# Modulation sums spread over head turns, compression over 128 rows, feed-forward modulation chunks through a scratch slot

## What was changed

- The sums of the chunks 5 to 9 of layer 0 are no longer done a whole chunk at a time; `SUMS_IN_SLOT` says how many pairs of instructions go at the end of each head turn. Chunk 4 is summed later, and the loads' order in `SEQ` follows.
- The compression contracts 128 rows at a time (two tokens by 64 values) in place of 64, for keys and values alike, so each needs 16 matmuls and not 32. The values come out as rows and are copied to their blocks directly, without a transpose.
- The 14 modulation chunks of the feed-forward leave the ring; they are loaded into the two halves of the scratch slot, each half as soon as the sum of the chunk before has read it.
- Some semaphores are merged, and the forgetting attention's transposes share one bank.

```diff
+SUMS_IN_SLOT = (0, 0, 0, 1, 2, 0, 2, 2, 2, 1, 1, 2, 2, 0, 2, 3, 0, 0, 0, 0, 0, 0)
+SUMS = [sum(SUMS_IN_SLOT[:s]) for s in range(NH + 3)]
...
     dve("gate_rows")
-    modulation(4)
     pe("gate_T")
...
+    modulation(4)
+    proj(3)
+    proj(4)
     modulated(*((4,) if l == 0 else (10, 11)))
-    proj(3)
-    modulation(5)
-    proj(4)
...
+        if l == 0:
+            for n in range(SUMS[s], SUMS[s + 1]):
+                c, k = divmod(n, KC // 2)
+                if c and k == 2:
+                    modulated(4 + c)
+                dve("ada_sum", 5 + c, 2 * k)
...
-SEQ = [(0,) + k for k in ADA[:4] + WINS[:2] + ADA[4:5] + WINS[2:3] + ADA[5:6] + WINS[3:4] + ADA[6:7] + WINS[4:5] + ADA[7:8]
-       + WINS[5:6] + ADA[8:9] + WINS[6:] + ADA[9:10] + WOUT]
+SEQ = [(0,) + k for k in ADA[:4] + WINS[:2] + ADA[4:5] + WINS[2:4] + ADA[5:6] + WINS[4:5] + ADA[6:8] + WINS[5:6]
+       + ADA[8:9] + WINS[6:] + ADA[9:10] + WOUT]
...
-for _u in range(7):
-    SEQ += [(0, "ffn", 3 * _u + j) for j in range(3)] + [(l, "ada", c) for l, c in ADA_FFN[2 * _u:2 * _u + 2]]
+SEQ += [(0, "ffn", c) for c in range(21)]
...
+ADA_AFTER = {AT[(0, "ffn", 0)] + 3 * (n // 2) + (5 if n % 2 else 3): n for n in range(len(ADA_FFN))}
...
+            def modulation_load(n):
+
+                l, c = ADA_FFN[n]
+                for i in range(2):
+                    sp.wait_ge(ada_free[i], n + 1)
+                    rows = t["ada_w"][l, 512 * i:512 * i + 512, 512 * c:512 * c + 512]
+                    sp.dma_start(ada_half[i], rows.rearrange("(k p) n -> p k n", p=128)).then_inc(ada_full[i], 16)
+
             for n, (l, kind, c) in enumerate(SEQ):
+                if n - 1 in ADA_AFTER:
+                    modulation_load(ADA_AFTER[n - 1])
...
-                    for j in range(32):
-                        mm(ps[1][0:DH, 0:NCMP], cmpw[DH:128, j, :], cmpx[DH:128, j, :], start=j == 0, stop=j == 31)
-                        last = mm(ps[2][0:NCMP, 0:DH], cmpx[0:DH, j, :], cmpw[0:DH, j, :], start=j == 0, stop=j == 31)
+                    for a in range(2):
+                        for j in range(16):
+                            last = mm(ps[2 - a][0:NCMP, 0:DH], cmpx[:, a, j, :], cmpw[:, a, j, :], start=j == 0, stop=j == 15)
...
             def modulation(j):
 
-                for k in range(0, KC, 2):
-                    ada_sum(*ADA_FFN[j], k)
+                l, c = ADA_FFN[j]
+                a = acc[:, c % 2, :]
+                dve.wait_ge(acc_reduced, 12 * l + c - 1)
+                for i in range(2):
+                    dve.wait_ge(ada_full[i], 16 * (j + 1))
+                    for k in range(4):
+                        w = ada_half[i][:, k, :]
+                        if i == k == 0:
+                            do(TS(a, w, cond[:, 0:1], None, ALU.mult))
+                        else:
+                            ins = STT(a, w, cond[:, 4 * i + k:4 * i + k + 1], a, ALU.mult, ALU.add)
+                            do(ins, acc_ready if (i, k) == (1, 3) else None)
+                    dve.sem_inc(ada_free[i], 1)
```

More of the change, by code:

```diff
@@ L81 @@
 N_B, N_P, N_STICK = count(BKINDS, NH), count(PKINDS, NH), H
+SUMS_IN_SLOT = (0, 0, 0, 1, 2, 0, 2, 2, 2, 1, 1, 2, 2, 0, 2, 3, 0, 0, 0, 0, 0, 0)
+SUMS = [sum(SUMS_IN_SLOT[:s]) for s in range(NH + 3)]
+assert SUMS[-1] == 5 * KC // 2
 def mixer_order(l):
@@ L137, in mixer_order @@
     pe("proj", 6, 0)
-    modulated(*((5,) if l == 0 else ()))
     pe("compress")
     dve("nsa_gates")
-    modulation(6)
     pe("nsa_T")
@@ L148, in mixer_order @@
     fill = [(7, 0), (7, 1), (8, 0), (8, 1), (9, 0), (9, 1), (10, 0), (10, 1), (11, 0), (11, 1), (12,), (13,), (14, 0), (14, 1), (15, 0), (15, 1)]
+    last_sum = NH
     for s in range(NH + 2):
@@ L168, in mixer_order @@
             pe("kv_T")
-            modulated(*((6,) if l == 0 else ()))
             dve("conv", 0)
@@ L176, in mixer_order @@
             act("cmp_exp")
-            modulation(7)
         elif s == 2:
@@ L185, in mixer_order @@
             dve("conv", 3)
-            modulated(*((7,) if l == 0 else ()))
             dve("cmp_take")
-        elif s == 4:
-            modulation(8)
         elif s == 5:
             dve("finish", 0)
-            modulated(*((8,) if l == 0 else ()))
         elif s == 6:
             act("tanh")
+        elif s == 7:
             dve("mqk")
-            modulation(9)
-        elif s == 8:
-            modulated(*((9,) if l == 0 else ()))
         elif s == 9:
@@ L211, in mixer_order @@
             act("rstd", "mlstm")
+        elif s == 14:
             dve("mlstm_end")
@@ L235, in mixer_order @@
             pe("wout", 1, 1, (2,))
+        if l == 0:
[4 more added lines that the diff above has]
+                dve("ada_sum", 5 + c, 2 * k)
+            if SUMS[s] < 5 * KC // 2 == SUMS[s + 1]:
+                last_sum = s
+            if s == last_sum + 1:
+                modulated(9)
     for half, tt in ((0, 0), (1, 0), (0, 1), (1, 1)):
@@ L349, in program @@
         cmp_region = sb("cmp_region", [128, 32 * DH])
-        cmpw = cmp_region[:, :].rearrange("p (j d) -> p j d", d=DH)
+        cmpw = cmp_region[:, :].rearrange("p (a j d) -> p a j d", a=2, d=DH)
         nT = cmp_region[:, 0:4 * S].rearrange("p (v n) -> p v n", n=S)
@@ L381, in program @@
         nqk = spare[:, 1024:1920].rearrange("p (t v d) -> p t v d", t=TT, v=7)
-        cmpx = spare[:, 1920:2400].rearrange("p (j n) -> p j n", n=NCMP)
+        cmpx = spare[:, 1920:2400].rearrange("p (a j n) -> p a j n", a=2, n=NCMP)
         mh = spare[:, 2400:2912].rearrange("p (t h d) -> p t h d", t=TT, h=H)
+        ada_half = [spare[:, 2048 * i:2048 * i + 2048].rearrange("p (k n) -> p k n", n=512) for i in range(2)]
         kvT = sb("cmp_kv_T", [128, S])
@@ L395, in program @@
         kcT = sb("k_cmp_T", [128, NCMP])
-        vpad = sb("v_cmp_T", [DH, H, 32])
         vblk = sb("v_cmp_blocks", [128, H, DH])
@@ L452, in program @@
         x_in = sem("x_in")
-        reverse_in = sem("reverse_in")
         rel_saved = sem("rel_saved")
@@ L460, in program @@
         gate2_in = sem("gate2_in")
-        router_in = sem("router_in")
         out_saved = sem("out_saved")
         ring_full = [sem(f"ring_full{i}") for i in range(RING)]
+        ada_full = [sem(f"ada_full{i}") for i in range(2)]
+        ada_free = [sem(f"ada_free{i}") for i in range(2)]
         ring_free = [sem(f"ring_free{i}") for i in range(RING)]
@@ L502, in program @@
         kcn_ready = sem("kcn_ready")
-        vpad_ready = sem("vpad_ready")
         kv_T = sem("kv_T")
@@ L524, in program @@
         o_free = sem("o_free")
-        mo_tanh = sem("mo_tanh")
         mix_ready = sem("mix_ready")
@@ L609, in side_loads @@
                 sp.dma_start(gate[:, 0, :], t["ada_b"][l:l + 1, 2 * D:3 * D].to_broadcast([128, D])).then_inc(layer_in, 16)
-                sp.dma_start(cmpw[0:DH, :, :], t["nsa_cmp_wk"][l].rearrange("(j d) e -> d j e", d=DH)).then_inc(layer_in, 16)
-                sp.dma_start(cmpw[DH:128, :, :], t["nsa_cmp_wv"][l].rearrange("(j d) e -> d j e", d=DH)).then_inc(layer_in, 16)
+                sp.dma_start(cmpw[:, 0, :, :], t["nsa_cmp_wk"][l].rearrange("(j r) e -> r j e", r=128)).then_inc(layer_in, 16)
+                sp.dma_start(cmpw[:, 1, :, :], t["nsa_cmp_wv"][l].rearrange("(j r) e -> r j e", r=128)).then_inc(layer_in, 16)
+            def modulation_load(n):
[4 more added lines that the diff above has]
+                    sp.dma_start(ada_half[i], rows.rearrange("(k p) n -> p k n", p=128)).then_inc(ada_full[i], 16)
             for n, (l, kind, c) in enumerate(SEQ):
+                if n - 1 in ADA_AFTER:
+                    modulation_load(ADA_AFTER[n - 1])
                 if n == 2:
@@ L618, in _ @@
                     gate_weights(0)
-                    sp.dma_start(reverse, t["reverse"]).then_inc(reverse_in, 16)
+                    sp.dma_start(reverse, t["reverse"]).then_inc(bias_in, 16)
                 if n == PRE:
@@ L634, in _ @@
                 put(n, slot_view(n, w), m[l, :, c0:c0 + w].rearrange("(k p) n -> p k n", p=128))
-            sp.dma_start(rw[:, :, :], t["moe_router_w"][0].rearrange("(k p) n -> p k n", p=128)).then_inc(router_in, 16)
+            sp.dma_start(rw[:, :, :], t["moe_router_w"][0].rearrange("(k p) n -> p k n", p=128)).then_inc(gate_w_in, 16)
             experts = [t[n].rearrange("a e r c -> (a e r) c") for n in ("moe_wg", "moe_wu", "moe_wd")]
@@ L670, in _ @@
             do = Ordered(pool, pool_seq)
-            for a in (vpad[:, :, :], vblk[:, :, :], pc[:, :, :, :]):
+            for a in (vblk[:, :, :], pc[:, :, :, :]):
                 do(nc.gpsimd.memset(a, 0.0))
@@ L764, in tanhs @@
                     do(act.activation(mqkT[:, :, :], conv[:, :, :], ACT.Tanh, scale=0.5), conv_tanh)
-                    do(act.activation(mo[:, :, :], mo[:, :, :], ACT.Tanh, scale=0.5), mo_tanh)
+                    do(act.activation(mo[:, :, :], mo[:, :, :], ACT.Tanh, scale=0.5), conv_tanh)
                     act.preload_act_table_set(LOG_EXP)
```

(40 more changed lines are left out.)

## The program it belongs to

```python
for l in range(DEPTH):
    mod = cond @ ada_w[l] + ada_b[l]
    sh1, sc1, g1, sh2, sc2, g2 = [m[:, None, :] for m in jnp.split(mod, 6, axis=-1)]
    h = rmsnorm(x, norm1_g[l]) * (1.0 + sc1) + sh1
    ...
    mix = jnp.concatenate([y_a, y_b, y_c, y_d], axis=-1)
    x = x + g1 * (mix @ w_out[l])
    h = rmsnorm(x, norm2_g[l]) * (1.0 + sc2) + sh2
    f = swiglu(h, ...) if l % 2 == 0 else moe_swiglu(h, ...)
    x = x + g2 * f

def compress(tok, w):          # blocks of 32 tokens x 64 values, 15 blocks, to 64 values each
    return (tok[:, cmp_idx] + cmp_pos).reshape(B, n_cmp, NSA_CMP_BLOCK * Dh) @ w
```

## Baseline

| what | value |
|---|---|
| median of three runs | 1805.0 us (1804.81 to 1807.34) |
| the profiled execution | 1810.84 us, its span 1808.9 us |
| TensorE busy | 1679.2 us (93%) |
| VectorE busy | 498.6 us (28%) |
| ScalarE busy | 208.3 us (12%) |
| HBM moved over the span | 266 GB/s on average |
| one load of a feed-forward slot | 1536 KB (`ffn_wg`, `ffn_wu`, `ffn_wd`) |
| one load of a modulation chunk | 2048 KB (`ada_w`) |

### Profiler output for the unedited kernel

One profiled execution on the slowest core, in us unless ns is written; L12 is line 12 of the kernel. 1 busy time (PEld: TensorE's weight loads), 2 busy tenths in 40 slices (PEclk: granted clock), 3 DMA queues, 4 the chain that ended last, 5 costly groups with the idle time before them and its releaser, 6 DMA issues.

```text
span 1808.9 us, 17269 instructions
## 1 busy us (share of the span) xinstructions
PE 1679.2 (93%) x6820; PEld 910.8 (50%) x6820; DVE 498.6 (28%) x1009; ACT 208.3 (12%) x463; POOL 1.1 (0%) x8
## 2 busy tenths in 40 slices
PE   2897998979998999979999999999799999999997
PEld 2564664545544666664445444454344554444543
DVE  6557343443335264351111011110001110111102
ACT  1112132000002032220001000010000010000100
POOL 0000000000000000000000000000000000000000
PEclk8879898999999899979999999999899999999999
DMA  9933422587578210029998999989978989999893
GB/s 346 289 120 116 163 82 82 190 253 258 213 260 305 94 48 1 1 76 394 368 387 329 390 388 363 371 320 391 389 263 320 388 328 390 387 362 368 324 392 144
DMA packets 221795, 481.65 MB, mean 266 GB/s; under 512 B 15592, under 2 KB 33384, under 8 KB 221712
## 3 DMA queue, kind: packets, MB, share of 16 engines
q1 hardware_dynamic: 220264, 478.64, 72.2%
q10 hardware_dynamic: 1448, 1.84, 0.4%
HBM read 479.41 MB, written 1.06 MB: 266 GB/s over the span
## 4 chain that ended last, share of the span: by engine, by line
PE 75%; DMA 7%; DVE 4%; issue 4%; SPq 4%; PEld 3%; ACT 1%; DVEq 0%; ACTq 0%; PEldq 0%
PE bank L1204 23%; PE bank L1233 12%; PE bank L1199 11%; PE bank L1225 6%; PE bank L962 5%; DMA ring<-in_ffn_wg 4%; PE bank L1173 3%; PE bank L953 3%; PEld bank L1204 2%; DMA ring<-in_ada_w 2%; PE bank L1278 2%; DMA ring<-in_moe_wu 1%; PE bank L1211 1%; DVE ada_acc L1413 1%; PE bank L1294 1%
## 5 line engine op out<-in xcount | busy, mean ns | idle before, releaser
L1204 PE MATMUL bank<-ring,h_T 128*128 128x512 f32 (+1 forms) x896 | 362.1, 559 | 28.6 <-DMA ring<-in_ffn_wg 14.0
L1233 PE MATMUL bank<-ring,m_qk_T 128*128 128x512 f32 x624 | 277.7, 597 | 0.7 <-ACT m_qk_T L827 0.7
L1204 PEld LDWEIGHTS bank<-ring,h_T 128*128 128x128 f32 x896 | 170.5, 194 | 195.0 <-issue 133.3
L1204 PE MATMUL bank<-ring,cmp_region 128*128 128x512 f32 x448 | 197.1, 593 | 0.0
L1233 PEld LDWEIGHTS bank<-ring,m_qk_T 128*128 128x128 f32 x624 | 116.2, 190 | 144.8 <-issue 140.9
L1758 DVE SCALAR_TENSOR_TENSOR m_s_region<-s_v,bank 128x512 f32<-128x512 f32 (+1 forms) x70 | 39.1, 558 | 419.9 <-ACT s_v L820 419.7
L820 ACT ACTIVATE s_v<-bank 128x512 f32<-128x512 f32 (+1 forms) x70 | 34.6, 494 | 1001.2 <-PE bank L1204 669.3
L1204 PEld LDWEIGHTS bank<-ring,cmp_region 128*128 128x128 f32 x448 | 83.6, 190 | 99.1 <-issue 99.1
L1413 DVE SCALAR_TENSOR_TENSOR ada_acc<-ring,cond,ada_acc 128x512 f32<-128x512 f32 x168 | 126.3, 752 | 6.0
L1762 DVE SCALAR_TENSOR_TENSOR m_s_region<-m_s_region,bank 128x512 f32<-128x512 f32 (+1 forms) x70 | 39.1, 558 | 294.4 <-PE bank L1204 197.7
L962 PE MATMUL bank<-ring,h_T 128*128 128x512 f32 (+1 forms) x320 | 119.1, 523 | 0.0
(11 more groups left out here) (322 smaller groups left out, 1115.7 us busy)
## 6 DMA issues: line engine op xcount, KB each, us to landing
ring<-in_moe_wg SPq DMA_DIRECT2D x56, 2048.0 KB, 9.8
ring<-in_moe_wu SPq DMA_DIRECT2D x56, 2048.0 KB, 14.5
ring<-in_moe_wd SPq DMA_DIRECT2D x56, 2048.0 KB, 18.9
ring<-in_ada_w SPq DMA_DIRECT2D x24, 2048.0 KB, 12.8
ring<-in_w_in SPq DMA_DIRECT2D x10, 2048.0 KB, 12.0
ring<-in_ffn_wg SPq DMA_DIRECT2D x6, 1536.0 KB, 13.7
ring<-in_ffn_wu SPq DMA_DIRECT2D x6, 1536.0 KB, 13.9
ring<-in_ffn_wd SPq DMA_DIRECT2D x6, 1536.0 KB, 10.2
```

What stands on the lines that cost most here:

```text
L1204: last = mm(ps[4 + part][:, 0:w], xT[st.into][:, k, 128 * st.tile:128 * st.tile + 128], view_at(slot, w)[:, k, :], start=k == 0, stop=k == ...
L1233: last = mm(ps[st.y + half][:, :], hbT[:, j % 2, 128 * q:128 * q + 128], down_at(st.slots[2], st.w)[:, q, 512 * half:512 * half + 512], st ...
```

## A guess before measuring

It took three places to count: late feed-forward weights, layer 0's sums in blocks before head work, and the compression's matmul records. Sum: 1805 - 45 - 18 - 18 = 1724 us, range 1690 to 1765, MoE unchanged.

## Measured

Change in run time: -4.5%.

The kernel after takes 1723.33 us (median of four runs, 1722.13 to 1724.94) against 1804.9 us of the kernel before on the same chip; the ratio is 0.9547, 95% interval 0.953 to 0.9563. The profiled spans are 1808.9 and 1723.1 us; the profiled execution of the kernel before took 1810.84 us, some 6 us above its median, so spans differ by 4 us more than medians do. Three marks that both traces have cut them into stages: the first matmul of the feed-forward, the first transpose of the norm after it, and the first matmul of the router.

The account below looks back on a forecast made before the run.

Parts of the forecast that it names:

- 45 us from the feed-forward: Dense feed-forward: with modulation chunks out of the ring, the unit period falls from 34.9 to about 28 us, saving about 45 us.
- 18 us from layer 0's heads: Layer 0's head stage: sums given out in pairs mostly hide in VectorE's gaps, saving 18 of the 30.5 us.
- 18 us from the compression: Compression in both layers: half as many matmul records save 9 us a layer, 18 us in both.
- The way to a slower end: Feed-forward: loads waiting on the one scratch slot hold back weights, period 40 us, ending at 1822 us; slower given 0.05.

## Review

### Why the prediction came out as it did

The forecast was 1724 us and 1723.33 us were measured. That closeness is luck: the terms of its sum were off in both directions and made up for each other. It took 45 us from the feed-forward, 18 us from layer 0's heads and 18 us from the compression. The traces show 19.7 us in the feed-forward, 23.2 us in layer 0's heads beyond what the same stretch of layer 1 lost, about 33 us for the compression (15.9 us in layer 1's mixer, and in layer 0 the 17.2 us that the same stretch of layer 1 lost), and 8.6 us ahead of layer 0's heads that no term had.

**The main cause.** The largest gain that one run shows by itself is the compression's: put alone into the kernel before, it took the time from 1805.79 to 1775.58 us, 30.2 of the 82 us (24 to 41 us by the interval). The sums of layer 0 and the order of their loads come next with 28 to 30 us by the stretches (23.2 us among the heads, 4.6 to 6.4 us ahead of them), of which about half belongs to one late transfer; no run took them together, and the two are too close for a sure order. The feed-forward's chunks outside the ring come last: putting them back costs 16 us by the medians, and 14.1 us in the feed-forward's stage.

**The feed-forward: the term of 45 us was mis-sized, 19.7 us came.** The forecast let the unit's period fall from 34.9 us to about 28 us, near the transfer time of 25.2 us. It never checked that against TensorE. In the kernel after the engine works without a gap, and a unit takes 33.2 us. The trace of the kernel before said so: in the period of 34.9 us that the forecast used, TensorE was busy 33.21 us, and in the whole feed-forward it idled 266.0 - 250.4 = 15.6 us. A load of 16 to 18 us in the chain of waits is not a stall of that length: the chain runs through the transfer while TensorE does the rest of the unit before.

The idle time was not spread over the units either. These are the period ahead of the one that the forecast used, and that one (length, busy time of TensorE, weight loads, VectorE, ScalarE and GpSimd, clock, DMA share, GB/s; kernel before):

```profile
380.58:425.31 44.73, 34.98 (x111) 19.89 (x110) 14.05 (x22) 1.97 (x4) 0.00 (x0) 0.89 0.81 239
425.31:460.18 34.87, 33.21 (x98) 17.77 (x97) 14.74 (x23) 1.97 (x4) 0.00 (x0) 1.00 0.71 256
```

The first has 9.75 of the 15.6 us. There the queue issues layer 1's four small loads, from 381.20 to 395.76 us, ahead of the unit's first weight load. The second has 1.7 us, the periods about these two 0.3 us or less, and the rest lies at both ends of the feed-forward. In the kernel after the queue issues the same small loads from 298.69 to 310.85 us, and TensorE does not wait: the weight load's lead of a unit covers them.

The idle time fell to 1.5 us (246.24 - 244.77), and the matmuls themselves got 5.6 us shorter with the clock at 0.99 in place of 0.96. The mechanism was right in kind: with the chunks put back into the ring the waits for the first weight load return, 7.9 us of idle time in the unit with the small loads, and the kernel takes 16 us more. But, cut another way, 5.6 of the 19.7 us belong to another part of the change: with the chunks put back the feed-forward takes 264.9 us, as it does in the kernel before with only the new compression, and not the 270.6 us of the kernel before. How the compression does that is open.

**Layer 0's heads: 18 us forecast, 23.2 us measured.** From the key and value projection to the output, layer 0 was 30.5 us longer than layer 1 and is now 7.2 us longer. The reason given, blocks of sums in front of head work, was the smaller part: with the new order of loads but the sums in blocks, the kernel takes 1732.95 us, 9.6 us more than with the sums spread (7 us by the ratios to the kernel before). The larger part was that the last chunk's load landed after VectorE had come to its sum: moving only that sum three turns later took the kernel before from 1807.75 to 1792.47 us, and 13.4 us from its heads by the profile.

**Ahead of layer 0's heads: no term forecast, 8.6 us measured.** The key and value projection starts at 67.5 us and not at 76.1 us. The old chain has the transfer of chunk 4 there (16.85 us) and its sum up to 69.0 us, and only then the turn of the bias tiles on TensorE, 5.49 us long at a granted clock of 0.50; in the new one that turn starts at 65.13 us and takes 2.60 us at 1.00. Some of the 8.6 us is chance: in two kernels that are the same as the kernel before up to this point, the projection starts 2.2 and 4.0 us earlier than in its profile. That leaves some 4.6 to 6.4 us. No run took this part by itself.

**The compression: 9 us a layer forecast, 14.5 us measured on the matmuls.** The step that failed was that half as many records at the same pace take half the time. The run of the compression's matmuls went from 18.2 to 3.68 us in layer 1, and the number of records does not set it: with the kernel after put back to 64 rows and twice as many records, but keys and values in one form, it takes 3.68 us too, and the kernel 1724.92 us. The old pairs took turns between a matmul that loads 64 columns and one that loads 15. At full clock a record in these turns takes 95 ns; with all values first and then all keys 60 ns for the values, which load 64 columns; in one form on the two halves of the rows 29 ns (3.68 us for 128). The Trainium skill, "TensorEngine Tiling (Array Packing)", section Key Properties, says that a change of the tiling mode, not only of the tile, drains the engine. The 95 against 60 ns agree with it if loads of 64 and of 15 columns are two modes, which no trace here shows, and no run isolates the drain from the other things that taking turns changes.

The second part of the 14.5 us is the clock. 128 records at 95 ns would be 12.2 us; the other 6 us come with the clock, which fell to 0.50 during the run in both layers and was still there behind it (up to 631 us in layer 1, where the run ends at 628.37). In the kernel after, the run is over in 3.68 us and the clock stays at 1.00. Grouping the same matmuls of the kernel before by form, values first and then keys, took the run to 10.2 us in layer 1 and the kernel from 1805.79 to 1786.48 us.

**The way to a slower end** that the forecast named was that the single scratch slot would hold up the queue and with it the feed-forward's weights. It does hold the queue up: of the waits of the queue that issues the loads, between 250 and 500 us of the kernel after, the largest is for the sums (L1845 gives the scratch half back; us, times, longest):

```profile
SPq L625 <- DVEq L1845: 87.7, 18, 25.1
SPq L608 <- PEq L1256: 70.2, 5, 14.5
```

But a weight slot now comes round after two units, and in the whole feed-forward TensorE waits for no load.

### What to carry to other kernels

Before a wait is priced by its length in the chain, look at the idle time of the limiting engine in that stage, unit by unit: removing waits can give back no more than that, and here it was 15.6 us where 45 had been read out of the chain, and most of it lay in one unit. Work of a second rank on an engine that takes its work in order is dear in two ways: as a block, and more so when its data comes late; spread it, and place it behind the landing of its transfer. Where many small matmuls follow one another, give them all one form (the same number of loaded columns and rows) or group them by form: grouping alone was worth 19.3 us here. Matmuls over 64 rows that take turns between the two halves of the rows, into two banks, did as well here as half as many over 128.

### What the runs showed of the hardware that was not expected

- Matmuls of 64 rows that take turns between the upper and the lower half of the rows, all of one form and into two banks, cost no more than half as many of 128 rows: 128 records and 64 records both in 3.68 us.
- The granted clock fell to 0.50, the 1.2 GHz level, while TensorE was shown busy without a gap: in the kernel before, during the turns of small matmuls, from 1.00 (611 to 613 us) to 0.50 (615 to 617 us), and, with all the compression's matmuls for the values ahead of all for the keys, in the second half of the run (0.69 from 600 to 602 us, 0.50 from 602 to 606 us). In the five kernels whose run takes 3.68 us it stayed at 1.00 there. The Trainium skill, "TensorE: Matmul & The Clock Gate", section What's actually happening, ties the level to how busy the engine has lately been. By the profile's busy time alone these rows do not bear that out, since the engine is shown busy throughout in 64-row matmuls of few columns.
- After eight microseconds without a matmul (175 to 183 us of the kernel before) the clock was at 0.50, and so it was for the next eight, with TensorE busy 7.42 of them.
